# Twelve merge gate tiles moved from the third stage into the chunks of the RWKV loops

### Which function is being tuned?

```python
def _merge(cr, branches, lp):
    gates = jax.nn.sigmoid(cr['merge'].astype(F32) + lp['b_merge'])
    gates = gates.reshape(*gates.shape[:2], N_BRANCH, D_MODEL)
    mixed = sum(gates[:, :, i] * br for i, br in enumerate(branches))
    return mixed @ lp['w_out']

# RWKV-7, both directions, context first, then latent
def step(S, xs):
    r_t, w_t, k_t, v_t, kk_t, a_t = xs
    sa = jnp.einsum('bhvk,bhk->bhv', S, kk_t)
    S = (S * w_t[:, :, None, :] - sa[..., None] * (kk_t * a_t)[:, :, None, :]
         + v_t[..., None] * k_t[:, :, None, :])
    return S, jnp.einsum('bhvk,bhk->bhv', S, r_t)
```

### What does the change do?

The weight groups of the merge gates are dealt anew: each pass now has eight groups (`EACH`), five for the preparation as before and three for the loop. Each of the twelve chunks computes one tile in bank 3, its eight matmuls dealt to six points of the chunk (`SHARES`, `gate_part`), and ScalarE stores it at the end of its chunk's work. Bank 3 held the outputs of the second direction, which now take the other half of bank 2; VectorE adds the two outputs after both states. The twelve tiles leave the third stage.

```diff
@@ -171,11 +171,12 @@
         for name, col in (("r", C_R), ("k", C_K), ("v", C_V)):
             g.append((name + str(h), [("w_in", col + h * HALF, HALF, 0)], HT))
         own = ada[NADA * (h + 1):NADA * (h + 2)]
-        late = merge[FILL * h:FILL * (h + 1)]
+        late = merge[EACH * h:EACH * h + FILL]
         g += own[0:3] + late[0:3]
         for n in range(3, NADA):
             g.append(own[n])
             g += late[n:n + 1]
+        g += merge[EACH * h + FILL:EACH * (h + 1)]
     for h in range(2):
         for name, col in (("cval", C_CVAL), ("cgate", C_CGATE)):
             g.append((name + str(h), [("w_in", col + h * GW, GW, 0)], 2))
@@ -183,9 +184,6 @@
                       ("qk", C_Q), ("rv", C_RV), ("rg", C_RG)):
         for h in range(2):
             g.append((name + str(h), [("w_in", col + h * GW, GW, 0)], NCH if name == "rv" else 2))
-        if name == "lg":
-            g += merge[2 * FILL:2 * FILL + 4]
-    g += merge[2 * FILL + 4:]
     for n in range(D // GW):
         g.append(("out%d" % n, [("w_out", n * GW, GW, 0)], LCH))
     return g
@@ -193,6 +191,7 @@
 
 NADA = 2 * D // GW
 FILL = 5
+EACH = KT
 GROUPS = weight_groups()
 GIDX = {g[0]: n for n, g in enumerate(GROUPS)}
 TILE0 = {}
@@ -451,7 +450,7 @@
     last.then_inc(k.sem("tile_done"), 1)
 
 
-def gate_out(k, act, name, j):
+def gate_out(k, act, name, j, bank=None):
 
     n = int(name[5:])
     m, b = n // 2, 2 * (n % 2) + j
@@ -460,6 +459,7 @@
     act.wait_ge(k.sem("tile_done"), T + 1)
     if q >= 2:
         act.wait_ge(k.sem("gates_out%d" % (q % 2)), 16 * (q // 2))
+    lat = lat if bank is None else k.bank[bank]
     act.activation(k.stage[:, q % 2, :], lat, ACT.Sigmoid, bias=k.col("b_merge", b * KT + m)).then_inc(k.sem("tile_free"), 1)
     act.wait_ge(k.sem("tile_free"), T + 1)
     act.dma_start(k.gates_dram[m, b], k.stage[:, q % 2, :]).then_inc(k.sem("gates_out%d" % (q % 2)), 16)
@@ -478,7 +478,7 @@
 
 def mix_count(name, j):
 
-    return TILE0[name] + j - TILE0["lora0"] - (NADA + 2 * FILL if name[-1] == "1" and name[0] in "rkv" else 0)
+    return TILE0[name] + j - TILE0["lora0"] - (NADA + 2 * EACH if name[-1] == "1" and name[0] in "rkv" else 0)
 
 
 
@@ -639,6 +639,7 @@
         for g in range(2):
             if g:
                 self.loops_done(pe, g)
+                pe.wait_ge(k.sem("tile_free"), TILE0["r1"])
             else:
                 pe.wait_ge(k.sem("h_ready"), 2 * KT)
                 project(k, pe, "lora0", 0, True)
@@ -717,6 +718,7 @@
 
         pe.wait_ge(k.sem("lora_ready"), 2)
         self.loops_done(pe, 2)
+        pe.wait_ge(k.sem("tile_free"), TILE0["cval0"])
         for c in range(LCH):
             pe.matmul(k.bank[4 + c], self.glo[:, c * P:(c + 1) * P], self.g2, start=True, stop=True).then_inc(k.sem("gates_done"), 1)
         for j in range(2):
@@ -728,7 +730,7 @@
             ins.then_inc(k.sem("turned"), 1)
 
     def fill(self, g, n):
-        return "merge%d" % (FILL * g + n // 2), n % 2
+        return "merge%d" % (EACH * g + n // 2), n % 2
 
     def fill_tile(self, g, n):
         name, j = self.fill(g, n)
@@ -886,6 +888,22 @@
     def hh(self, h):
         return (h % 2) * 2 + h // 2
 
+    SHARES = {"first": (1, 1, 1, 2, 2, 1), "lat": (1, 2, 1, 2, 1, 1), "last": (2, 2, 4, 0, 0, 0)}
+
+    def gate_part(self, pe, g, i, point):
+
+        k = self.k
+        share = self.SHARES["last" if i == NCH - 1 else "lat" if i >= CCH else "first"]
+        name, j = self.fill(g, 2 * FILL + i)
+        if point == 0:
+            k.await_weights(pe, name)
+            pe.wait_ge(k.sem("tile_free"), TILE0[name] + j)
+        for kt in range(sum(share[:point]), sum(share[:point + 1])):
+            ins = pe.matmul(k.bank[3], k.slot(name)[:, kt, j * P:(j + 1) * P], k.hT[:, kt, CTX:TOK], start=(kt == 0),
+                            stop=(kt == KT - 1))
+            if kt == KT - 1:
+                ins.then_inc(k.sem("tile_done"), 1)
+
     def chunk_tensor(self, pe, g, i):
         k = self.k
         it = NCH * g + i
@@ -904,9 +922,11 @@
                     ins = pe.matmul(k.bank[d][:, h * HS:(h + 1) * HS], self.MK[buf][d][:, self.hh(h), 0, :],
                                     self.value(d, g, i, h), start=False, stop=True, skip_group_check=True)
             ins.then_inc(k.sem("rhs_done"), 1)
+        self.gate_part(pe, g, i, 0)
         self.lv_d(pe, it)
         if more:
             self.scores(pe, 0, it + 1)
+        self.gate_part(pe, g, i, 1)
         for d in range(2):
             pe.wait_ge(k.sem("rhs_copied"), 2 * it + d + 1)
             pe.wait_ge(k.sem("lv_kept"), LV * (it + 1))
@@ -914,6 +934,7 @@
                 ins = pe.matmul(k.bank[d][:, HALF + h * HS:HALF + (h + 1) * HS], self.XT[:, d, self.hh(h), :],
                                 self.rhs[d][:, h * HS:(h + 1) * HS], start=True, stop=True)
             ins.then_inc(k.sem("u_done"), 1)
+        self.gate_part(pe, g, i, 2)
         if more:
             for d in range(2):
                 pe.wait_ge(k.sem("u_copied"), 2 * it + d + 1)
@@ -928,14 +949,17 @@
             self.scores(pe, 1, it + 1)
         if lat:
             self.outputs(pe, 0, g, i)
+        self.gate_part(pe, g, i, 3)
         if more:
             self.lv_a(pe, it + 1)
+        self.gate_part(pe, g, i, 4)
         if lat:
             self.outputs(pe, 1, g, i)
         if more:
             self.lv_b(pe, it + 1)
             for d in range(2):
                 self.turn(pe, d, it + 1)
+            self.gate_part(pe, g, i, 5)
             self.lv_c(pe, it + 1)
 
     def value(self, d, g, i, h):
@@ -947,13 +971,14 @@
         it = NCH * g + i
         buf = it % 2
         pe.wait_ge(k.sem("u_copied"), 2 * it + d + 1)
-        pe.wait_ge(k.sem("y_added%d" % d), LCH * g + 1 + i - CCH)
+        for e in range(2):
+            pe.wait_ge(k.sem("y_added%d" % e), LCH * g + 1 + i - CCH)
         for j in range(HT):
-            pe.matmul(k.bank[2 + d][:, j * P:(j + 1) * P], self.rho(d, j, self.chunk(d, i)),
+            pe.matmul(k.bank[2][:, d * HALF + j * P:d * HALF + (j + 1) * P], self.rho(d, j, self.chunk(d, i)),
                       self.S0z[d][:, 2 * j:2 * j + 2, :].rearrange("p a b -> p (a b)"), start=True, stop=False,
                       skip_group_check=True)
             for h in (2 * j, 2 * j + 1):
-                o = k.bank[2 + d][:, h * HS:(h + 1) * HS]
+                o = k.bank[2][:, d * HALF + h * HS:d * HALF + (h + 1) * HS]
                 pe.matmul(o, self.L1[buf][d][:, self.hh(h), :], self.U[d][:, h * HS:(h + 1) * HS], start=False, stop=False,
                           skip_group_check=True)
                 ins = pe.matmul(o, self.MK[buf][d][:, self.hh(h), 1, :], self.value(d, g, i, h), start=False, stop=True,
@@ -1034,6 +1059,7 @@
             self.keep_lv(act, first, 0, 12)
             for i in range(NCH):
                 self.chunk_scalar(act, NCH * g + i, i < NCH - 1)
+                gate_out(k, act, *self.fill(g, 2 * FILL + i), bank=3)
         act.wait_ge(k.sem("variance"), NORM["gn"] + 1)
         rstd = self.rstd.rearrange("p a b -> p (a b)")
         act.activation(rstd, rstd, ACT.Sqrt).then_inc(k.sem("root"), 1)
@@ -1271,10 +1297,11 @@
                 dve.wait_ge(k.sem("y_done%d" % d), n + 1)
                 if more:
                     self.new_state(dve, link, d, i)
+            for d in range(2):
                 dve.wait_ge(k.sem("y_added%d" % d), n + 1)
                 dve.wait_ge(k.sem("y_added%d" % (1 - d)), n + 1)
                 y = self.Y[:, self.chunk(d, i) - CCH, g * HALF:(g + 1) * HALF]
-                dve.tensor_tensor(y, y, k.bank[2 + d][:, 0:HALF], ALU.add).then_inc(k.sem("y_added%d" % d), 1)
+                dve.tensor_tensor(y, y, k.bank[2][:, d * HALF:(d + 1) * HALF], ALU.add).then_inc(k.sem("y_added%d" % d), 1)
 
     def new_state(self, dve, link, d, i):
 
@@ -1419,8 +1446,6 @@
             project(k, pe, "lx%d" % (n // 2), n % 2, True)
         for n in range(4):
             project(k, pe, "lg%d" % (n // 2), n % 2, False)
-        for n in range(4 * FILL, 4 * FILL + 8):
-            project(k, pe, "merge%d" % (n // 2), n % 2, False)
         pe.wait_ge(k.sem("rwkv_out"), BT)
         pe.wait_ge(k.sem("wb_in"), 64)
         for n, (name, j) in enumerate(self.TAIL):
@@ -1430,8 +1455,6 @@
                 self.values(pe, name, j)
             else:
                 project(k, pe, name, j, name == "qk1")
-        for n in range(4 * FILL + 8, 4 * KT):
-            project(k, pe, "merge%d" % (n // 2), n % 2, False)
 
         pe.wait_ge(k.sem("gate_read"), 16)
         pe.wait_ge(k.sem("conv_done"), EARLY)
@@ -1541,8 +1564,6 @@
             T, lat, _ = tile_banks(k, "lg%d" % (n // 2), n % 2)
             act.wait_ge(k.sem("tile_done"), T + 1)
             act.activation(k.Al[:, n, :], lat, ACT.Gelu_apprx_tanh).then_inc(k.sem("tile_free"), 1)
-        for n in range(4 * FILL, 4 * FILL + 8):
-            gate_out(k, act, "merge%d" % (n // 2), n % 2)
         for n, (name, j) in enumerate(self.TAIL):
```

### What does the profiler show before the change?

The page is one execution under the profiler, slowest core; times in us unless marked ns, Lnnn a source line. Parts: engine busy times, 40 slices in busy tenths (PEclk is TensorE's granted clock), DMA queues, the critical chain, the costliest instruction groups (busy, mean ns, idle before and its releaser), DMA issues.

```text
span 2077.3 us, 21394 instructions
## 1 busy us (share of the span) xinstructions
PE 1665.6 (80%) x8643; PEld 891.2 (43%) x8643; DVE 806.8 (39%) x1252; ACT 378.3 (18%) x703; POOL 223.5 (11%) x354
## 2 busy tenths in 40 slices
PE   6987878897986888999969776999288777877781
PEld 2553437864445773544644332458122222222220
DVE  1436662325673335597561453435311111101114
ACT  2003322312312231012552210001000000000001
POOL 0000001100001111595000000100100000000001
PEclk9998885999995698999989898999599999999896
DMA  9122264003232002223102105652289999999993
GB/s 314 51 77 75 82 229 157 2 26 101 66 102 88 1 2 61 61 66 117 41 21 98 56 0 198 185 205 101 112 338 428 428 429 428 428 428 428 428 429 138
DMA packets 149192, 364.94 MB, mean 176 GB/s; under 512 B 5931, under 2 KB 118941, under 8 KB 135677
## 3 DMA queue, kind: packets, MB, share of 16 engines
q1 hardware_dynamic: 135824, 320.28, 40.8%
q0 software_dynamic: 5904, 26.19, 3.4%
q10 hardware_dynamic: 7390, 17.43, 2.2%
HBM read 329.76 MB, written 34.11 MB: 175 GB/s over the span
## 4 chain that ended last, share of the span: by engine, by line
PE 64%; DMA 14%; DVE 9%; issue 6%; ACT 5%; SPq 1%; POOL 0%; POOLq 0%; ACTq 0%; DVEq 0%
PE bank L450 22%; DMA arena<-in_e_w 10%; PE bank L2241 8%; PE bank L1942 5%; PE bank L449 3%; PE bank L1955 3%; PE bank L2255 2%; PE bank L777 2%; PE bank L914 1%; DMA mod_rows<-arena 1%; PE bank L904 1%; DMA arena<-in_w_ada 1%; PE bank L1478 1%; PE bank L1460 1%; PE bank L900 1%
## 5 line engine op out<-in xcount | busy, mean ns | idle before, releaser
L450 PE MATMUL bank<-arena 128*128 128x512 f32 x1136 | 521.7, 602 | 19.5 <-issue 14.5
L450 PEld LDWEIGHTS bank<-arena 128*128 128x128 f32 x1136 | 218.9, 193 | 242.6 <-issue 235.8
L2241 PE MATMUL bank<-arena 128*64 128x512 f32 x1088 | 264.5, 645 | 68.5 <-DMA arena<-in_e_w 51.0
L2241 PEld LDWEIGHTS bank<-arena 128*64 128x64 f32 x1088 | 82.1, 148 | 240.1 <-issue 175.8
L2255 PE MATMUL bank<-arena 128*64 128x512 f32 x544 | 130.4, 635 | 19.5 <-issue 10.1
L2298 DVE TENSOR_TENSOR arena<-arena,bank 128x512 f32<-128x512 f32 x17 | 17.4, 1026 | 312.6 <-PE bank L2241 312.6
L1942 PE MATMUL bank<-arena 128*128 128x512 f32 x256 | 112.1, 600 | 15.9 <-DMA arena<-in_ret_proj 15.9
L1226 DVE TENSOR_TENSOR arena<-bank,arena 128x256 f32<-128x256 f32 (+1 forms) x128 | 53.9, 482 | 145.4 <-PE bank L777 145.0
L1712 DVE SCALAR_TENSOR_TENSOR arena<-arena 128x512 f32<-128x512 f32 x90 | 102.8, 1142 | 3.2
L2255 PEld LDWEIGHTS bank<-arena 128*64 128x64 f32 x544 | 41.9, 146 | 97.2 <-issue 84.9
L1942 PEld LDWEIGHTS bank<-arena 128*128 128x128 f32 x256 | 49.1, 193 | 79.6 <-issue 79.4
(11 more groups left out here) (405 smaller groups left out, 2073.6 us busy)
## 6 DMA issues: line engine op xcount, KB each, us to landing
arena<-in_e_w SPq DMA_DIRECT2D x102, 2048.0 KB, 19.6
arena<-in_w_ada SPq DMA_DIRECT2D x24, 1024.0 KB, 6.6
arena<-in_w_in SPq DMA_DIRECT2D x21, 1024.0 KB, 5.7
arena<-in_w_in SPq DMA_DIRECT2D x33, 512.0 KB, 5.5
expert_rows<-arena SPq DMA_DIRECT2D x1, 12288.0 KB, 41.7
expert_rows<-arena ACTq DMA_DIRECT2D x17, 512.0 KB, 11.1
gate_tiles<-arena ACTq DMA_DIRECT2D x32, 256.0 KB, 2.1
arena<-gate_tiles SPq DMA_DIRECT2D x8, 1024.0 KB, 7.7
```

The costliest lines, as they stand in the source:

```text
L450: last = pe.matmul(lat[:, 0:LAT], lhs, k.hT[:, kt, CTX:TOK], start=(kt == 0), stop=(kt == KT - 1))
L2241: ins = pe.matmul(bank[2 + w][half(u), :], self.xT[:, kt, half(u)], k.we[name][u][:, kt, :], start=(kt == 0), stop=(kt == KT - 1))
```

### What were the times without the change?

| | |
|---|---|
| time, median of 3 runs | 2078.27 us (2069.61 to 2091.27) |
| the profiled execution | 2079.12 us, span 2077.3 us |
| mean granted TensorE clock | 0.887 |
| TensorE matmul busy | 1665.6 us (80%) |
| VectorE busy | 806.8 us (39%) |
| ScalarE busy | 378.3 us (18%) |
| GpSimd busy | 223.5 us (11%) |
| TensorE's share of the chain that ended last | 64% |
| first loop | about 301 to 435 us |
| second loop | about 641 to 777 us |
| third stage up to the convolution's sums | about 808 to 1157 us |

### What was expected?

The prediction took TensorE to set the pace where the change acts. From 2078 us, less 38 us in the third stage, plus 65 us in the loops, it summed to 2105 us, taken as 2104, range 2076 to 2132.

### Did it help?

The kernel now needs 0.63% more time.

The changed kernel takes 2092.93 us (2085.81 to 2100.25, 20 runs) against 2077.87 us before (20 runs): ratio 1.0063, 95% interval 1.0048 to 1.0078, so 15 us slower (0.6%). The profiled execution of the changed kernel spans 2092.0 us.

The account below looks back on a forecast made before the run.

Parts of the forecast that it names:

- Six latent chunks take the full 6.9 us.: Loops: a tile part placed where TensorE has no gap is pure addition, 6.9 us in each of six latent chunks.
- The four context chunks and the two last ones hide 3 us each: Loops: TensorE's idle gaps in these six chunks hide an estimated 3 us of each tile, 18 us off 83.
- I let the two cancel: Loops' slow stretch: tiles cost double there, but denser work may end it sooner; net effect on the sum taken as nothing.
- the loops pay 83 - 18 = 65 us: Both loops: twelve tiles add 83 us of TensorE work, less 18 us hidden in gaps, so 65 us.
- A latent chunk takes 27 us at clock 0.51 and 20 us at 1.00: Loops: reading of a latent chunk's time at low and full clock, used for the clock term.
- The third stage gives back 10 us ahead of the gates and 28 us behind them: Third stage, around the first recurrence gates: eight tiles ahead return 10 us, four behind return 28 us, together 38 us.
- a fear of the prediction: Ahead of the first recurrence gates: the new TensorE idle could let the clock fall; no size given.
- The shared bank was forecast at under a microsecond a chunk: Loops: the shared output bank and the reordered additions should cost under a microsecond a chunk.
- the loops' term: Both loops: the 65 us added to the forecast for the twelve tiles, after 18 us taken as hidden.
- The strongest rival of the prediction: Start of both loops: large matmuls raise the clock, saving about 40 us, ending near 2064 us; no chance of its own.
- its 7 us a chunk: Start of both loops: the rival's clock saving per chunk, for some six chunks, about 40 us.

### Why the prediction had the direction right, and where its sum was off

The main cause: TensorE was the busy engine of the latent chunks, and ahead of the LRU gates it was not the one that set the end. The change took matmul work from a place where most of it was free and put it where it is paid one for one. At full clock a latent chunk went from 20.5 to 27.4 us, the 6.9 us of a tile. With seven of the eight tile matmuls left out of the latent chunks, and every wait and store kept, the kernel took 2044.2 instead of 2092.9 us. With six tiles' worth of matmuls added back ahead of the gates it took 2093.8 us, the same. The loss stayed at 15 us because the same matmuls also brought the clock up in the loops, which gave back about 31 us of the 83 us that the twelve tiles take at full clock.

Each of the two loops has six chunks: two of context, three latent ones that also prepare the next chunk, and a last latent one that does not. Step by step:

- "Six latent chunks take the full 6.9 us." Right at full clock, and no part of the tile was hidden: the output matmuls already filled the waits for ScalarE, and the 1.57 us that were left lie ahead of the transposes, where no part of a tile stands. In the two traces the six grew by about 35 us and not 41, since the first latent chunk of loop two had stood at a mean clock of 0.65 before and did not get longer (29.5 and 28.2 us).
- The four context chunks and the two last ones hide 3 us each, 18 us in all. Wrong for the last ones. They grew by the full tile, from 13.0 to 20.3 us in loop one: in the kernel before, such a chunk has one wait of note, 0.96 us. Over both loops TensorE's idle time fell from 49.7 to 40.1 us, so at most some 10 us were hidden.
- The clock costs tiles double in the slow stretch and may end it sooner: "I let the two cancel", so the loops pay 83 - 18 = 65 us. This step failed. The two loops together grew by 43 us. Twelve tiles are 83 us at full clock, but TensorE's busy time grew by only 52 us: the clock gave back about 31 us, and the forecast had put it at nothing. With the 10 us less of idle time that makes the 43 us. The loops' time at 1.2 GHz fell from about 134 to 45 us; as an estimate from that, 89 us at half speed, with TensorE busy for 82% of it, are worth at most about 36 us. That the large matmuls did this is shown: eight of them in each context chunk of the kernel before, and nothing else changed, took the second context chunk from 28.6 us at clock 0.56 to 24.1 us at 1.00, as in the changed kernel. The Trainium skill, "TensorE: Matmul & The Clock Gate", section "What's actually happening", says that the throttled state is the default and activity releases it; this pair of runs agrees in the direction, 0.56 to 1.00.
- A latent chunk takes 27 us at clock 0.51 and 20 us at 1.00. A misreading that made the clock look cheaper. The stretch of 27 us (689 to 716 us) is no chunk: it has 222 matmul records where a latent chunk has about 265. Between its own borders the chunk took 29.5 us at a mean clock of 0.65.
- The third stage gives back 10 us ahead of the gates and 28 us behind them. Right: 10.5 and 25.3 us. Ahead of the gates VectorE's convolution set the time, and TensorE's wait for it grew to 45.56 us. Behind them, moving just four tiles into the context chunks shortened the stretch from 180.8 to 153.3 us. Most of the missing 3 us behind them is a fear of the prediction that came true and had no price in its sum: the clock fell during the new wait, and the first gate's matmuls took 4.7 us at clock 0.56 where they had taken 2.6 us at 1.00.
- The shared bank was forecast at under a microsecond a chunk. Alone it left the time at 2078.8 us, ratio 0.9992 with an interval of 0.9965 to 1.0019.
- A term that was not in the sum: the preparation of pass two grew by 6.8 us in the profiled execution. The kernel with the shared bank alone, which does not touch that stretch, also shows 5.0 us more there, and the one with matmuls added to the context chunks 9.3 us. How much of it the change makes is open.

Sum from the trace: +43 in the loops, +7 in the preparation, -36 in the third stage, +1 elsewhere: 15 us, where 27 was forecast. So the loops' term was 22 us too high, and it is luck that the preparation and the gates took 9 us of that back. At 0.6% the change also ended within 1%, which had been given 0.35, and not slower by over 1%, which had been given 0.55.

The strongest rival of the prediction, that the clock comes up at the start of both loops and saves about 40 us, thus had its mechanism right, and the size was 31 us. That it came so near is partly luck, as its 7 us a chunk came from the misread stretch. It ended near 2064 us because it set the gain against 65 us for the loops, where 18 us were already taken off as hidden.

What stays open is the clock over the whole program. With matmuls added to the context chunks alone the loops were 3.8 and 1.8 us shorter, but the whole kernel took 2084.2 us against 2079.4 (ratio 1.0013, interval 0.9988 to 1.0038). A lower clock showed again in a latent chunk of loop two, 26.3 us at 0.74. The kernel with four gate tiles in the context chunks shows the same in the same chunk, 25.9 us at 0.75, and a preparation of pass two longer by 9.5 us. Two kernels that agree speak against chance; why the low stretches come to these places, no run here shows. Nor can one trace price a stretch to better than about 5 us: the shared bank alone moved as much between the preparation and loop two, at the same total.

### What carries over to other kernels?

Before moving work from one stage to another, read both places: what the engine waits for where the work is taken out, and how long its single waits are where it is put in. An engine that is busy 88% of a chunk with single waits of 1.0 and 1.6 us can't take 7 us more, however finely the work is dealt. A fill costs little where the engine waits for others, or where it runs at its lower clock and the fill brings the clock up. What it earns depends on the place that it leaves: the four tiles that stood behind the gates, moved into the context chunks, brought 27 us, and the other eight, moved from ahead of the gates into the latent chunks, lost 40 us.

### What was not expected of the hardware?

- More work made a chunk shorter: 16 records more, and 24.1 instead of 28.6 us, because the granted clock was 1.00 and not 0.56. By itself this gain did not reach the end of the kernel (2084.2 against 2079.4 us).
- In loop one of the kernel before TensorE was busy for 112 of 136 us, and still the granted clock was 1.2 GHz for some 60 us of that stretch.
- A sigmoid at the end of each chunk, among ScalarE's copies, cost no load of its table. The six of loop one took 0.67 to 0.69 us each, with no table load between 301 and 458 us. The Trainium skill, "ScalarE: Activation LUTs", section "Table sets: the hidden batching unit", says that cheap functions such as copy are in every set; the trace agrees.
